# Two reorderings in the mixer heads of a hybrid layer: a PSUM evacuation ahead of two weight copies on ScalarE, and a weight residual ahead of a masked product on VectorE

### Which function is being tuned?

```python
def hybrid_mixer(xn, w_in, ...):
    proj = xn @ w_in
    gate_b, gate_c, u, qkv, z, a, b = jnp.split(proj, SPLIT_AT, axis=-1)
    y_a = gate_b * causal_depthwise_conv(gate_c * u, conv_mix_w)
    ...
    qkv = jax.nn.silu(causal_depthwise_conv(qkv, qkv_conv_w))
    ...
    o = gated_delta_rule(q, k, v, g, beta)
    o = rms_norm(o, gdn_norm_w) * jax.nn.silu(z)
    return jnp.concatenate([y_a, y_b], axis=-1) @ w_out

# in gated_delta_rule, for each chunk
decay = exp(g_i - g_j), lower triangle
lower = strict(kb @ k.T) * decay
sol = triangular_solve(lower + eye, [v * beta, kb * exp(g)])
intra = (q @ k.T) * decay
```

### What was edited?

On ScalarE the evacuation of GC's first piece is placed ahead of the two weight copies for UU and GB. On VectorE the low half of GC's weights is placed ahead of the waits for the decay and of gk, where it stood between gk and gq. Nothing is added or left out.

```diff
@@ ScalarE, mixer(h, last)
+                gc_piece(0)
                 hi_part(2, use(h, UU))
                 hi_part(0, use(h, GB))
-                gc_piece(0)
                 grp(h, "ttr0", rT)
                 gc_piece(1)
                 gc_piece(2)
@@ VectorE, mixer(h, last)
                 grp(h, "vtr")
+                lo_part(1, use(h, GC))
                 for g in range(3):
                     dve.wait_ge(dexp_done, h * 3 + g + 1)
                 grp(h, "gk")
-                lo_part(1, use(h, GC))
                 grp(h, "gq")
                 grp(h, "mtr")
```

### Where does the old version spend its time?

One profiled execution on the slowest core, in us unless ns is written; L12 is line 12 of the kernel. 1 busy time (PEld: TensorE's weight loads), 2 busy tenths in 40 slices (PEclk: granted clock), 3 DMA queues, 4 the chain that ended last, 5 costly groups with the idle time before them and its releaser, 6 DMA issues. The chain is left out here.

```text
span 1376.3 us, 19090 instructions
## 1 busy us (share of the span) xinstructions
PE 1279.3 (93%) x7496; PEld 1123.7 (82%) x7496; DVE 906.0 (66%) x1042; ACT 719.3 (52%) x919; POOL 153.5 (11%) x143
## 2 busy tenths in 40 slices
PE   6999999999999999999987999999999999999950
PEld 5889998999899989878876888888888888888740
DVE  6763457344734473424346889888888888998818
ACT  7350325132513350523234777787788777778723
POOL 0020111011101110610001110011111111001000
PEclk9999999999999999999987999999999999999975
DMA  7100000000010100336217999999999999999848
GB/s 201 47 16 31 16 31 31 31 17 31 32 32 16 35 28 1 123 122 224 107 53 278 341 365 380 372 382 383 388 376 383 381 376 374 375 384 366 314 162 344
DMA packets 38046, 273.55 MB, mean 199 GB/s; under 512 B 8147, under 2 KB 8403, under 8 KB 25700
## 3 DMA queue, kind: packets, MB, share of 16 engines
q1 hardware_dynamic: 28340, 251.67, 48.5%
q0 software_dynamic: 9216, 16.80, 3.2%
q10 hardware_dynamic: 432, 4.27, 0.8%
HBM read 260.11 MB, written 29.36 MB: 210 GB/s over the span
## 5 line engine op out<-in xcount | busy, mean ns | idle before, releaser
L904 DVE TENSOR_TENSOR w_lo<-w_raw,w_hi 128x2048 fp32r<-128x2048 f32 x192 | 433.5, 2286 | 59.3 <-ACT w_hi L690 59.3
L690 ACT ACTIVATE w_hi<-w_raw 128x2048 fp32r<-128x2048 f32 x192 | 357.3, 1917 | 16.4 <-PE bank L563 10.4
L1196 PE MATMUL bank<-xn_hi,p_hi 128*128 128x364 f32 (+1 forms) x672 | 228.8, 341 | 2.1 <-DVE p_lo L1647 2.1
L1198 PE MATMUL bank<-xn_hi,p_lo 128*128 128x364 f32 (+1 forms) x672 | 216.6, 322 | 0.0
L1197 PE MATMUL bank<-xn_lo,p_hi 128*128 128x364 f32 (+1 forms) x672 | 216.3, 322 | 0.0
L561 PE MATMUL bank<-w_hi,xgT_hi 128*128 128x512 f32 x512 | 207.1, 405 | 4.1 <-DVE xgT_lo L953 4.1
L563 PE MATMUL bank<-w_hi,xgT_lo 128*128 128x512 f32 x512 | 201.9, 394 | 0.0
L562 PE MATMUL bank<-w_lo,xgT_hi 128*128 128x512 f32 x512 | 201.5, 394 | 0.0
L1196 PEld LDWEIGHTS bank<-xn_hi,p_hi 128*128 128x128 f32 x672 | 127.6, 190 | 2.9 <-DVE p_lo L1647 2.5
L1197 PEld LDWEIGHTS bank<-xn_lo,p_hi 128*128 128x128 f32 x672 | 127.7, 190 | 0.3
L1198 PEld LDWEIGHTS bank<-xn_hi,p_lo 128*128 128x128 f32 x672 | 127.4, 190 | 0.0
(11 more groups left out here) (232 smaller groups left out, 1973.2 us busy)
## 6 DMA issues: line engine op xcount, KB each, us to landing
w_raw<-in_w_down SPq DMA_DIRECT2D x32, 2048.0 KB, 9.1
w_raw<-in_w_gate SPq DMA_DIRECT2D x31, 2048.0 KB, 11.0
w_raw<-in_w_up SPq DMA_DIRECT2D x31, 2048.0 KB, 9.6
p_raw<-in_w_tiles SPq DMA_DIRECT2D x28, 512.0 KB, 3.3
arena<-y_rows SPq DMA_DIRECT2D x8, 1024.0 KB, 12.3
arena<-in_tokens SPq DMA_DIRECT2D x10, 416.0 KB
w_out_raw<-in_w_out SPq DMA_DIRECT2D x4, 1024.0 KB, 8.1
arena<-in_tokens SPq DMA_DIRECT2D x8, 512.0 KB, 4.4
```

Of the source, the lines that this page charges most:

```text
L690: nc.scalar.activation(w_hi[m][:, half], wraw[m][:, half], ACT.Copy).then_inc(hi_done[m], 1)
L904: nc.vector.tensor_tensor(w_lo[m][:, half], wraw[m][:, half], w_hi[m][:, half].bitcast(F32), ALU.subtract).then_inc(lo_done[m], 1)
L1196: nc.tensor.matmul(out[:, 0:n], p_hi[slot][:, k, :], hi, start=(k == 0), stop=False)
L1198: m = nc.tensor.matmul(out[:, 0:n], p_lo[slot][:, k, :], hi, start=False, stop=(k == KD - 1))
```

### How fast was the old version?

| | |
|---|---|
| median of 3 runs | 1378.05 us (1377.73 to 1378.31) |
| the profiled execution | 1378.31 us, span 1376.3 us |
| TensorE (PE) busy | 1279.3 us, 93% |
| VectorE (DVE) busy | 906.0 us, 66% |
| ScalarE (ACT) busy | 719.3 us, 52% |
| GpSimd (POOL) busy | 153.5 us, 11% |
| mean granted TensorE clock | 0.968 |
| PE idle, 354 to 386 us (start of head 2 of 0 to 3) | one wait, 1.6 us, of mtr (L1315) for VectorE's gq (L1775) |
| VectorE before its first gk there | 0.24 us, for the product of L1312 |
| PE busy, 386 to 425 us | 38.70 of 39.00 us |

### What did the forecast say?

TensorE was taken to set the mixer's pace, so whatever holds it moves all that follows. The terms 8.2 - 0.15 - 3 x 0.75 made about +6 us: 1384.0 us, between 1380.5 and 1390.0.

### Did it help?

The edit cost 1.6% of the run time.

| | before | after |
|---|---|---|
| median | 1377.91 us (1377.73 to 1378.31, 4 runs) | 1401.03 us (1400.24 to 1402.39, 4 runs) |
| ratio, 95% interval | | 1.016 (1.0144 to 1.0175) |
| profiled execution, span | 1378.31 us, 1376.3 us | 1397.42 us, 1395.4 us |
| PE, DVE, ACT, POOL busy | 1279.3, 906.0, 719.3, 153.5 us | 1284.8, 913.9, 718.8, 153.5 us |

The changed kernel is slower by 23.12 us in the median and by 19.1 us in the profiled executions. The number of instructions is the same. It grew from 482.06 us (83.79 to 565.85) to 503.66 us (83.18 to 586.84), so by 21.60 us.

The account below looks back on a forecast made before the run.

Parts of the forecast that it names:

- VectorE's term: Mixer, GC's low part between two GpSimd products: chain 0.15 us shorter in head 0, 0.75 us in each of three heads.
- ScalarE's term: Mixer, two weight copies now before rT's evacuation: TensorE's z1 starts 2.05 us later a head, 8.2 us for four.
- the other branch: Mixer, low part waits behind all of GpSimd's work: VectorE's chain 1.4 us longer in each of three heads.
- the upper tail: Whole kernel about +12 us, if the low part waits behind all of GpSimd's work.
- The strongest way to the other side: Mixer: copies cost TensorE little as later waits shrink, VectorE's chain saves 1.4 us in three heads: 1375 us.

### Why was the prediction wrong, step by step?

The forecast was 1384.0 us, slower by 6 us; measured were 1401.03 us, slower by 23.1 us. Direction right, size far off. In the profiled mixer the forecast's terms make 5.8 us and the change cost 21.60 us. Of the difference, VectorE's term is 8.6 us (-2.4 forecast, 6.2 measured) and TensorE's clock, which had no term, 7.75 us; ScalarE's term was 0.5 us too high. So the direction came out right by ScalarE's term: VectorE's had the wrong sign.

**ScalarE's order: right in its waits.** The forecast said that the two weight copies, which had filled idle time of ScalarE before GC's first piece, would now stand between that piece and the evacuation that TensorE's z1 products (L1323) need, at 2.05 us a head. The changed kernel shows 1.92 us in each head, 7.7 us in all, and with this move alone the same 7.7 us.

**VectorE's order: the wrong branch.** The forecast took it that the low part (VectorE's subtraction for GC's weights), moved up ahead of the masked product gk, would get in between two of GpSimd's products, and gave 0.75 us back in each of three heads. It named the other branch (the low part waits behind all of GpSimd's work) as the upper tail, at 1.4 us a head. That branch came: in the third head the low part, 1.2 us of work, took 4.13 us, and ended 1.09 us after GpSimd's last product. It was also worth more: TensorE's waits grew by 1.8 us in each of three heads and by 0.8 us in the first, 6.2 us in all. A part of that: TensorE's products for gq, the masked product behind gk, ran before without a break behind those for gk. In the changed kernel they had to wait for gk on VectorE, and VectorE's gq (L1775) then waited 0.29 us for them:

```profile
379.88 0.59 DVE L1775 TENSOR_TENSOR arena<-bank,arena 104x416 f32<-104x416 f32 x1 [0.29 <-PE bank L1312]
```

The rows before held the warning. The low part there took 2.40 us, 1.32 us of that beside GpSimd's product, and ended 1.08 us after it; in this overlap it made next to no progress. An instruction that makes no progress beside another one gains nothing by starting earlier in the same overlap, and now gk stood behind it too. The proof is the run with VectorE's move alone in which GpSimd's 128x1040 product was also made to wait for the low part: the low part took 1.21 us, and the move that had cost 13.96 us by itself made the kernel 2.52 us faster (ratio 0.9984, 0.9975 to 0.9994).

The Trainium skill says in "SBUF — State Buffer", section "Who interferes with whom", that a VectorE instruction with two SBUF inputs contends with a GpSimd instruction that reads SBUF, and that the order of issue decides which of the two blocks. The traces agree that either can hold up the other: the low part went from 1.21 to 4.13 us, and where it got in first GpSimd's three mask products went from 2.70 to 3.73 us. They do not show what decides: in the third head the recorded start of the low part lies 0.04 us before that of GpSimd's third mask product in both kernels. VectorE's products with one input in PSUM hardly suffered: gk's three took 1.36 us with GpSimd done (changed kernel) and 1.37 us beside GpSimd (the run in which its large product came behind the low part).

**The clock: missing from the sum.** The forecast priced a wait at its own length and put nothing down for TensorE's clock. In the profiled mixer of 21.60 us more, waits are 13.85 us and 7.75 us are TensorE at the lower clock (1.2 GHz) behind them, in five stretches that cost 1.5 to 1.7 us each: 1.66, 3.05 and 3.04 us in heads 0 to 2, none in head 3 with the same waits. With useless products in those waits the clock stayed at full through all four heads, the mixer took 14.05 us more than before instead of 21.60 us, and the whole kernel 15.6 us more instead of 23.1 us. The Trainium skill, in "TensorE: Matmul & The Clock Gate", section "What's actually happening", says that the array's clock is set by how busy TensorE has been recently; the traces agree in that it fell after waits and stayed up when they were filled.

**Main cause.** Two new waits of TensorE in each head, one behind ScalarE's two copies (7.7 us) and one behind a low part that GpSimd holds up (6.2 us more than before), make 13.85 us; the falls of TensorE's clock after them add 7.75 us in the profiled mixer. VectorE's move alone cost 9.29 us in the mixer and ScalarE's 12.15 us, together 21.44 us. In the medians of the whole kernel they cost 13.96 and 12.32 us, in sum 3.2 us more than both moves together; some us outside the mixer, as told below, vary from run to run.

**The strongest way to the other side** that the forecast named was that later waits shrink and VectorE's shorter chain saves 1.4 us in three heads. The later waits did not change, as the mixer had none of size; VectorE's chain did get shorter, by 0.8 to 1.0 us in three heads, but only once GpSimd's large product was put behind the low part.

**What stays open.** What length of wait brings a fall is not shown. In the third head a wait of 1.59 us before mtr was followed by no fall in the kernel before, and one of 1.57 us by a fall with ScalarE's move alone; head 3 of the changed kernel had no fall after 3.20 and 1.92 us. The mean granted clock of the changed kernel's 18 executions on record goes from 0.960 to 0.967, and their times from 1395.28 to 1402.39 us. Outside the mixer the profiled runs differ by some us without a change of code: from the mixer's end to the first expert product 167.68 us before, 168.40 us after, 171.66 us with VectorE's move alone (mean granted clock 0.93, 0.93 and 0.90), and from there to the end 642.8 us before and 640.2 us after. The 23.1 us of the medians is 4 us more than the 19.1 us of the profiled run; two falls in head 3 too would give about 3 of them, an estimate from 1.5 us each, but no trace of those runs shows it. Nor do the runs say why, with the low part starting 2.03 us after GpSimd's first mask product in both cases, it got in ahead of the third mask product when GpSimd's large product had been made to wait, and only behind everything when it had not.

### What carries over to other kernels?

Before you move an instruction into a stretch where another engine is at work, look at what it did where the two already overlapped: one that ends a fixed time after the other's end is blocked, not slowed, and a move should put it outside the overlap or put the other engine behind it. Work that stands in an engine's idle time ahead of a piece that isn't ready costs nothing; the same work behind that piece delays whatever follows it. On a TensorE that is busy almost without a break, as here, price a new wait at more than its length: here 13.85 us of waits cost 21.60 us.

### What did the runs show of the hardware beyond what was expected?

- A VectorE subtraction of 128x1024 with both inputs in SBUF took 1.21 us alone and 4.13 us when started 3.04 us before the end of GpSimd's SBUF products. Where it was held up it ended 1.08 us (before, head 2), 1.09 us (after, head 2) and 1.08 us (after, head 0) after GpSimd's last product. The blocking goes both ways: where the low part got in first, GpSimd's 104x208 mask product took 1.66 us instead of 0.64 us.
- Waits of 1.57 to 3.41 us on a TensorE otherwise busy were followed, in part of the cases, by 3 to 4 us at the lower clock (1.2 GHz), at a cost of 1.5 to 1.7 us each. With products of no use put into the two waits of each head (ten of them in the wait of 1.92 us) it stayed at full in all four heads.
